# Decoder layer on eight cores: some weights cast straight into SBUF, constants issued at once, other scheduling numbers

## The chip, the cores and the metric

One Trainium2 chip, eight NeuronCores. Each core computes one of the eight batch elements, with nothing exchanged between the cores. The metric is the device time of the slowest core in microseconds; lower is better.

## The reference

One post-norm decoder layer on x of shape (8, 2048, 1024), float32. Cut to what is computed:

```python
z = x @ w_in
b_gate, c_gate, u, q, k, v, qi, ki, wi, gates = split(z)
y_a = b_gate * causal_depthwise_conv3(c_gate * u, conv_w)
ki = layer_norm(ki)
# indexer: each query keeps its 256 best keys
score = einsum("bqh,bqhs->bqs", wi, relu(einsum("bqhd,bsd->bqhs", qi, ki))), causal
sel = top_k(score, 256)
y_b = softmax(q @ k[sel] * 64 ** -0.5) @ v[sel]          # 8 heads, 2 kv heads
mix = sum(sigmoid(gates) * (stack([y_a, y_b]) @ w_branch)) @ w_o
h = layer_norm(alpha * x + mix)
out = layer_norm(alpha * h + relu(h @ w_up) ** 2 @ w_down)
```

## The kernel before

The sequence of 2048 rows is cut into 16 tiles of 128 and into 4 blocks `m` of 512. Everything is divided into units, tuples such as `("qi", j, m)`. `all_units` lists them in a nominal order; `parts_of` gives each unit's part on each engine (a cost, what it comes after, which PSUM banks it takes and frees); `Plan` (line 580) simulates this list greedily and so fixes the order of instructions on each engine. Of the parts that are ready an engine takes the one with the lowest rank, which is the unit's place in the list less its kind's entry in `LEAD` (line 568). Kinds in `URGENT` go ahead of all others. `BANKS` (line 570) says which of the eight banks a kind may take; kinds that it does not name take any. The engines then run their order blindly: an engine whose next unit is not ready waits, even where a later one is ready.

The phases, by what TensorE does:

- Start. GpSimd issues the loads `w_kw`, block 0 of the transposed x (four pieces), `w_qi`, `w_q`, `w_k`, `w_v` and blocks 1 to 3 of x, all cast from float32 to bfloat16 on the way. Before `w_qi` it waits for two pieces of block 0. SyncE waits for the same two pieces and then issues eight small constants (`ident`, ..., `convw`), which all count on one semaphore. VectorE's first unit, `const`, waits for that semaphore, so everything behind it on VectorE does too: `ki` (statistics of the indexer's keys, normed with GpSimd's `rstd`) and `kn`, after which TensorE may run the transposes `kit` and with them the indexer.
- Projections `ki`, `qi`, `q`, `k`, `v` of each block (line 852 is the matmul helper `project` for all 128x128 projections), the indexer for seven pairs of tiles (`ixa` line 905, the relu `rl` on ScalarE or VectorE, `ixb` line 922 into the banks `sacc`, `ixe` on VectorE), then ten steps of bisection `bis` per tile (a count on ScalarE or VectorE, a chain of tiny GpSimd operations), `mask`, and transposes `mk` (line 931).
- Attention of block m: `sc` (line 942), exp on ScalarE, the masking minimum on VectorE, `pv` (line 958) into the banks `acc`. The tiles `ptile` form a ring of six over all blocks in their order, so that block 1 must precede block 2.
- Gates (`ga`, `gb`; they need all projections done), convolution (`cc`, `cu`, `cb`). These fill TensorE beside the indexer and the attention. Gate values go out to DRAM (`g_scr`) and come back as `sgr`.
- Merge `pp` with `w_p`, output projection `wo` (line 994), first norm, then four groups of `up` and `down` (line 1020).

Weights used late reach SBUF in two steps in the kernel before. `PRE` (line 168) lists 40 GpSimd transfers, each half of an 8 KB-per-partition piece, which cast `w_p`, `w_o`, `w_dn` and `w_up` from float32 in DRAM to bfloat16 in DRAM at moments given by `pre_after`. Later SyncE loads the bfloat16 pieces. `w_p` (two pieces) and `w_dn` 0 to 2 are loaded when all masks are made, since they lie where the scores were.

`stats` (line 1156) and `residual` (line 1167) are the two norms' statistics: two residual halves, each as soon as its matmuls end, then two `bn_stats`, one aggregate.

Of the kernel before, what the change touches and what calls it, by code (L numbers as in the profile page):

```python
# [17 lines left out]
NF = DFF // 128  # L18
# [148 lines left out]

PRE = [(name, i) for name, n in (("w_p", 4), ("w_o", 4), ("w_dn", 16), ("w_up", 16)) for i in range(n)]


def pre_after(n):

    if n < 8:
        return "pool", ("bis", 3, n)
    if n < 24:
        return "pool", ("bis", 4 + 3 * (n - 8) // 4, 5)
    return "pe", ("cc", (n - 24) // 4, (n - 24) % 4)

# [178 lines left out]
def parts_of(u):  # L357
# [4 lines left out]
    def all_on(engine, units):  # L362
        return [(engine, x) for x in units]
# [117 lines left out]
    elif u == ("load", "w_p"):  # L481
        part("sp", 1.1, all_on("dve", masks_all()) + all_on("pool", pre_all("w_p")), lag=2.0, mb=1.0)
    elif u == ("load", "w_o"):
# [24 lines left out]
    elif kind == "pp":  # L508
        dc, m = u[1:]
        n = MERGE_AT[dc, m]  # L510
        after = [("sp", ("load", "w_p")), ("pe", ("pp",) + before(MERGE, n, 1))] + [("dve", ("ym", m, hp)) for hp in range(4)] + [("dve", ("cb", j, m)) for j in range(4)]
        part("pe", 8 * mm(512), after, take=[u + (0,), u + (1,)])
# [22 lines left out]
    elif kind == "wdn":  # L535
        q = u[1]
        part("sp", 0.55, all_on("pe", wdn_after(q)) + (all_on("dve", masks_all()) if q < 3 else all_on("pool", merge_all(["pp"])) if q == 5 else []) + all_on("pool", pre_all("w_dn")), lag=2.0, mb=0.56)
    elif u == ("load", "lnp2"):
# [7 lines left out]
    elif kind == "hr":  # L546
        t = u[1]
        part("sp", 0.55, [("dve", ("down", (t - 3) // 4, (t - 3) % 4))] if t > 2 else [("sp", ("lh", t))] + all_on("dve", [("wo", x) for x in range(NT)]), lag=2.0, mb=0.5)
    elif kind == "down":
        _, g, t = u  # L550
        part("pe", 64 * mm(512), all_on("dve", [("up", g, f) for f in range(NF)]) + all_on("sp", [("wdn", q) for q in range(8)]), take=[u + (0,), u + (1,)])
# [13 lines left out]
DMA_RATE = 0.18  # L565
WITH_PAIR = {2: (("attention", (0,)),), 4: (("attention", (2,)),), 5: (("attention", (3,)),), 7: (("projections", (2,)), ("projections", (3,)), ("attention", (1,)))}
AFTER_PAIRS = (("gates", ()), ("convolution", ()))
LEAD = {"sc": 300, "pv": 80, "ixa": 150, "rl": 150, "ixb": 150, "ga": 300, "gb": 300, "cc": 150, "cu": 150, "cb": 150, "q": -5, "k": -5, "v": -5, "qi": 5, "ki": 80, "kn": 80, "kit": 80, "pp": 20, "lh": 5, "ln": 5, "nb": 5, "hT": 5, "gw": -600, "up": -80}
SAME_SHAPE = 40
BANKS = {"sc": (0, 1, 2, 3), "ixl": (0, 1, 2, 3), "acc": (4, 6, 7), "sacc": (4, 5)}  # L570
URGENT = ("bis", "mask", "mk", "range", "ixe", "dn", "ym", "dw")
# [120 lines left out]
def declare(nc, counts, released, plan):  # L692
# [32 lines left out]
    k.out_d = nc.dram_tensor("out", [S, D], F32, kind="ExternalOutput").ap()  # L725
    k.pre = {name: nc.dram_tensor(name + "_b", [n, 128, 4096], BF16, kind="Internal").ap() for name, n in (("w_p", 2), ("w_o", 2), ("w_up", 8), ("w_dn", 8))}
    k.h_scr = nc.dram_tensor("h_scr", [S, D], F32, kind="Internal").ap()
# [422 lines left out]
def dve_program(k, units):  # L1150
# [16 lines left out]
    def residual(t, name, alpha, banks, loaded):  # L1167
        r = k.xr[t % 3]
        for half in range(2):
# [4 lines left out]
                                           in1=b.f32, op0=ALU.mult, op1=ALU.add).then_inc(*done.on(("res" + name, t, half)))  # L1174
            b.free(done, ("res" + name, t, half))

    for u in units:
# [218 lines left out]
        elif kind == "wo":  # L1396
            t = u[1]
            residual(t, "1", 2.0 * ALPHA, u, k.xr_in[t % 3].at(("in", t)))
            stats(k.xr[t % 3], k.st[t % 2], k.mv[t % 2], "1", t)
            v.wait_ge(*k.w_in_s["lnp1"].at("in"))  # L1400
# [46 lines left out]
def pool_program(k, units):  # L1447
# [14 lines left out]
    for u in units:  # L1462
# [94 lines left out]
def sp_program(k, units):  # L1557
# [8 lines left out]
    for u in units:  # L1566
        kind = u[0]
        if kind == "const":
            for piece in range(2):
                sp.wait_ge(*k.x_in[0][piece].at("in"))  # L1570
            for dst, src in ((k.ident, k.ident_d), (k.ident2, k.ident2_d), (k.ikg, k.ikg_d), (k.ikb, k.ikb_d), (k.triT, k.triT_d), (k.negtri, k.negtri_d), (k.pow2, k.pow2_d), (k.convw, k.convw_d)):
# [7 lines left out]
        elif kind == "gl":  # L1579
# [160 lines left out]
```

## Time and profile before

| | |
|---|---|
| median of 3 runs | 1137.6 us (1133.65 to 1268.12) |
| profiled execution, device time | 1137.53 us |
| its span, from the first to the last instruction, on the slowest core | 1136.5 us |
| spans of the eight cores | 1122.5 to 1136.5 us |
| mean granted TensorE clock of that core | 0.974 |
| TensorE busy | 1060.1 us, 93% |
| VectorE, ScalarE, GpSimd busy | 59%, 45%, 30% |

The device time is 1.0 us above the span. Busy time of TensorE holds matmuls at both levels of its clock, so a stretch can be fully busy and still lose time.

### The profile page before, as it was taken

The page shows a single profiled execution, that of the slowest core. Times are in us where ns is not written, and L with a number is a line of the kernel's source. Part 1 is how long each engine was busy: PE and PEld are TensorE (multiplying, and loading weights), DVE is VectorE, ACT ScalarE, POOL GpSimd, SP SyncE. Part 2 cuts the span into 40 slices and gives each one's busy share as a digit, 9 for nine tenths or more (in the row PEclk, how much of TensorE's full clock was granted, in tenths as well). Part 3 has the DMA queues.
Part 4 walks back from the last instruction along what each step waited for, and adds up shares of the span by engine and source line. Part 5 has one row for each costly group of instructions (what it writes and reads, how often), then busy time and mean ns, then how long its engine had stood idle before and what let it go on. Part 6 is the DMA issues. An engine that isn't in the chain of part 4 may idle for free.

```text
span 1136.5 us, 20768 instructions; the slowest of 8 cores (1122.5 to 1136.5 us)
## 1 busy us (share of the span) xinstructions
PE 1060.1 (93%) x6773; PEld 465.0 (41%) x6773; DVE 675.7 (59%) x1195; ACT 515.8 (45%) x715; POOL 340.2 (30%) x798
## 2 busy tenths in 40 slices
PE   3798999999999979998988999999999999999996
PEld 1343444344333434343333444444444444444443
DVE  0456967875887898887968968523322432342233
ACT  1376678896976784675722445500330033003200
POOL 5265646652430352002236955201000100110011
PEclk9898989999998999998999999999999999999999
DMA  9874448777287668956377877922441254125010
GB/s 118 136 93 58 57 57 168 149 149 171 112 156 122 84 76 123 210 122 199 100 224 239 281 268 233 309 96 75 149 151 71 75 175 158 39 74 186 1 56 38
DMA packets 35801, 152.19 MB, mean 134 GB/s; under 512 B 5360, under 2 KB 5616, under 8 KB 29424
## 3 DMA queue, kind: packets, MB, share of 16 engines
q1 hardware_dynamic: 28800, 115.59, 30.2%
q0 software_dynamic: 6896, 35.28, 24.4%
q8 instruction: 57, 0.93, 0.3%
q14 instruction: 48, 0.39, 0.1%
HBM read 152.57 MB, written 54.53 MB: 182 GB/s over the span
## 4 chain that ended last, share of the span: by engine, by line
PE 83%; issue 4%; DMA 4%; DVE 4%; ACT 2%; POOL 1%; SPq 0%; DVEq 0%; ACTq 0%; POOLq 0%
PE psum L852 43%; PE psum L1020 19%; PE psum L958 5%; PE psum L994 5%; PE psum L942 3%; PE psum L905 3%; PE psum L922 2%; DMA sgr<-g_scr 1%; DMA convw<-conv_w_t 1%; ACT ptile L1095 1%; ACT rtmp L1063 1%; DMA w_o<-w_o_b 1%; DMA xT<-x_t 1%; PE psum L1003 1%; PE psum L894 0%
## 5 line engine op out<-in xcount | busy, mean ns | idle before, releaser
L852 PE MATMUL psum<-mT,wup 128*128 128x512 bf16 x1024 | 223.1, 379 | 0.6 <-ACT rt L1146 0.6
L1020 PE MATMUL psum<-w_dn,upT 128*128 128x512 bf16 x1024 | 221.7, 379 | 0.0
L1146 ACT ACTIVATE rt<-psum 128x512 bf16<-128x512 f32 x128 | 76.3, 597 | 298.0 <-PE psum L852 297.9
L1095 ACT ACTIVATE ptile<-psum 128x1024 bf16<-128x1024 f32 (+3 forms) x160 | 135.9, 893 | 59.5 <-PE psum L942 59.3
L1020 PEld LDWEIGHTS psum<-w_dn,upT 128*128 128x128 bf16 x1024 | 100.2, 98 | 120.8
L852 PEld LDWEIGHTS psum<-mT,wup 128*128 128x128 bf16 x1024 | 99.8, 98 | 119.4 <-issue 0.7
L1420 DVE TENSOR_TENSOR upT<-rt 128x512 bf16<-128x512 bf16 x128 | 60.3, 476 | 137.3 <-ACT rt L1146 137.3
L1457 POOL TENSOR_SCALAR mv<-mv 128x1 f32<-128x1 f32 (+1 forms) x36 | 19.1, 530 | 404.0 <-DVE mv L1165 388.5
L1173 DVE SCALAR_TENSOR_TENSOR xr<-xr,psum 128x512 f32<-128x512 f32 x64 | 42.6, 682 | 139.8 <-PE psum L1020 137.3
L1299 DVE TENSOR_SCALAR_CACHE_REDUCE junk<-score,tk 128x512 bf16<-128x512 f32 (+6 forms) x70 | 107.7, 1539 | 25.0 <-POOL tk L1500 16.5
L852 PE MATMUL psum<-xT,w_gs 128*128 128x512 bf16 x512 | 121.7, 384 | 0.3 <-ACT sgs L1121 0.3
L1321 DVE TENSOR_TENSOR ptile<-ptile,maskT 128x1024 bf16<-128x1024 bf16 (+3 forms) x160 | 102.7, 675 | 16.3 <-ACT ptile L1095 16.3
L1078 ACT ACTIVATE junk<-score,tk 128x384 bf16<-128x384 f32 (+6 forms) x70 | 87.8, 1255 | 19.2 <-POOL tk L1506 6.9
L852 PE MATMUL psum<-xT,w_cv 128*128 128x512 bf16 x384 | 91.9, 385 | 2.4 <-ACT maskT L1086 0.9
L1063 ACT ACTIVATE rtmp<-psum 128x1024 bf16<-128x1024 f32 (+3 forms) x96 | 85.7, 916 | 11.2 <-PE psum L905 10.8
L1246 DVE TENSOR_SCALAR rtmp<-psum 128x1024 bf16<-128x1024 f32 (+3 forms) x56 | 60.1, 1078 | 26.1 <-PE psum L905 26.1
L852 PEld LDWEIGHTS psum<-xT,w_gs 128*128 128x128 bf16 x512 | 45.9, 98 | 67.8 <-issue 21.0
L1543 POOL TENSOR_TENSOR mT<-sgr 128x512 bf16<-128x512 f32 x32 | 42.9, 1346 | 83.4 <-DVE sgr L1393 83.4
L994 PE MATMUL psum<-w_o,mT 128*128 128x512 bf16 x256 | 60.2, 393 | 4.4 <-DMA w_o<-w_o_b 2.9
L958 PE MATMUL psum<-ptile,V 128*64 128x512 bf16 (+3 forms) x320 | 58.3, 366 | 4.2 <-DVE y_bT L1344 2.6
L942 PE MATMUL psum<-qT,kT 64*64 64x512 bf16 (+3 forms) x640 | 52.6, 371 | 9.3 <-ACT ptile L1095 8.7
L905 PE MATMUL psum<-kiT,qiT 64*64 64x512 bf16 (+3 forms) x608 | 52.0, 367 | 7.2 <-ACT rtmp L1063 4.1
(112 smaller groups left out, 1284.8 us busy)
## 6 DMA issues: line engine op xcount, KB each, us to landing
wup<-w_up_b SPq DMA_DIRECT2D x32, 1024.0 KB, 5.8
g_scr<-sgs SPq DMA_DIRECT2D x32, 512.0 KB, 6.5
sgr<-g_scr SPq DMA_DIRECT2D x32, 512.0 KB, 5.1
w_dn_b<-w_down POOLq DMA_DIRECT2D x16, 512.0 KB, 9.9
w_up_b<-w_up POOLq DMA_DIRECT2D x16, 512.0 KB, 7.7
w_dn<-w_dn_b SPq DMA_DIRECT2D x8, 1024.0 KB, 11.9
xr<-x SPq DMA_DIRECT2D x16, 512.0 KB, 6.1
h_scr<-nn SPq DMA_DIRECT2D x16, 512.0 KB, 5.9
```

The costliest lines, as they stand in the source:

```text
L852: i = nc.tensor.matmul(p, w(c), x[:, c, :], start=(c == 0), stop=(c == n - 1))
L905: i = nc.tensor.matmul(banks[e].f32[to:to + 64, 0:n], k.qiT[m % 2][64 * e:64 * e + 64, hh, q:q + 64], k.kiT2[64 * e:64 * e + 64, kc * 512: ...
L942: i = nc.tensor.matmul(banks[g].f32[64 * c:64 * c + 64, 0:n], k.kT[64 * g:64 * g + 64, j * 128 + 64 * c:j * 128 + 64 * c + 64], k.qT[m][64 ...
L958: i = nc.tensor.matmul(ps.of(("acc", m, hp, s)).f32[64 * g:64 * g + 64, 512 - n:512], k.ones if s else k.V[:, j, 64 * g:64 * g + 64], k.pt ...
L994: i = nc.tensor.matmul(b.f32, k.mT[m][:, c, (t % 4) * 128:(t % 4 + 1) * 128], k.w_o[half][:, c, :], start=(c == 0), stop=(c == NCH - 1))
L1020: i = nc.tensor.matmul(b.f32, k.upT[f][:, t * 128:(t + 1) * 128], k.w_dn[f // 4][:, f % 4, half * 512:(half + 1) * 512], start=(f == 0), s ...
L1063: nc.scalar.activation(out=k.rtmp[:, slot(i_, kc, hh), :, 0:n], in_=ps.both(("ixl", i_, kc, 2 * hh), n), func=AF.Relu).then_inc(*done.on(u))
L1078: nc.scalar.activation(out=k.junk[0][:, 0:n], in_=k.score[2 * (p % 2)][:, 0:n], func=AF.Sign, bias=sm[:, 8:9], scale=1.0, accum_out=sm[:, ...
L1095: nc.scalar.activation(out=k.ptile[:, a % RING, :, 0:n], in_=ps.both(u + (0,), n), func=AF.Exp, scale=0.125).then_inc(*done.on(("exp", m, ...
L1146: nc.scalar.activation(out=k.rt[n % 3], in_=ps.of(u).f32, func=AF.Relu).then_inc(*done.on(u))
L1299: nc.vector.tensor_scalar(out=k.junk[1][:, 0:n], in0=k.score[2 * (p % 2) + 1][:, 0:n], scalar1=sm[:, 8:9], scalar2=0.0, op0=ALU.is_ge, op1 ...
L1321: nc.vector.tensor_tensor(out=pt, in0=pt, in1=k.maskT[m % 2][:, j, 512 - n:512].unsqueeze(1).broadcast_to([128, 2, n]), op=ALU.min).then_i ...
```

## The change

- `w_p` (two pieces) and pieces 0 to 2 of `w_dn` leave `PRE`, which shrinks from 40 transfers to 30. GpSimd loads them from the float32 inputs straight into SBUF, casting on the way, in five transfers behind the same waits as before.
- SyncE issues the constants without waiting for x; GpSimd issues `w_qi` without waiting for x.
- `bn_stats` of a half is issued right behind that half's residual.
- The moments of `PRE`, the sequence of attention and projections among the pairs, `LEAD`, `SAME_SHAPE` and `BANKS` get other values.

```diff
-PRE = [(name, i) for name, n in (("w_p", 4), ("w_o", 4), ("w_dn", 16), ("w_up", 16)) for i in range(n)]
+PRE = [(name, i) for name, ns in (("w_o", range(4)), ("w_dn", range(6, 16)), ("w_up", range(16))) for i in ns]
 def pre_after(n):
-    if n < 8:
+    if n < 4:
         return "pool", ("bis", 3, n)
-    if n < 24:
-        return "pool", ("bis", 4 + 3 * (n - 8) // 4, 5)
-    return "pe", ("cc", (n - 24) // 4, (n - 24) % 4)
+    if n < 14:
+        return "pool", ("bis", n, 5)
+    return "pe", ("cc", (n - 14) // 4, (n - 14) % 4)
...
     elif u == ("load", "w_p"):
-        part("sp", 1.1, all_on("dve", masks_all()) + all_on("pool", pre_all("w_p")), lag=2.0, mb=1.0)
+        part("pool", 1.1, all_on("dve", masks_all()), lag=2.0, mb=2.7)
...
-WITH_PAIR = {2: (("attention", (0,)),), 4: (("attention", (2,)),), 5: (("attention", (3,)),), 7: (("projections", (2,)), ("projections", (3,)), ("attention", (1,)))}
-AFTER_PAIRS = (("gates", ()), ("convolution", ()))
-LEAD = {"sc": 300, "pv": 80, "ixa": 150, "rl": 150, "ixb": 150, "ga": 300, "gb": 300, "cc": 150, "cu": 150, "cb": 150, "q": -5, "k": -5, "v": -5, "qi": 5, "ki": 80, "kn": 80, "kit": 80, "pp": 20, "lh": 5, "ln": 5, "nb": 5, "hT": 5, "gw": -600, "up": -80}
-SAME_SHAPE = 40
-BANKS = {"sc": (0, 1, 2, 3), "ixl": (0, 1, 2, 3), "acc": (4, 6, 7), "sacc": (4, 5)}
+WITH_PAIR = {2: (("attention", (0,)), ("attention", (3,))), 3: (("projections", (2,)),), 4: (("attention", (2,)),), 5: (("projections", (3,)),)}
+AFTER_PAIRS = (("attention", (1,)), ("gates", ()), ("convolution", ()))
+LEAD = {"sc": 40, "ixa": 150, "rl": 150, "ixb": 150, "ga": 300, "gb": 300, "q": -600, "k": -600, "v": -600, "qi": -300, "ki": 5, "kn": 5, "kit": 5, "pp": -20, "wo": -40, "lh": 10, "ln": 10, "nb": 10, "hT": 10, "pre": -5, "gw": 40, "up": -5}
+SAME_SHAPE = 0
+BANKS = {"sc": (0, 1, 2, 3), "ixl": (0, 1, 2, 3), "acc": (5, 6, 7), "sacc": (4, 5, 6)}
...
-    def stats(r, st, mv, name, t):
-        for q in range(2):
-            v.wait_ge(*done.at(("res" + name, t, q)))
-            nc.vector.bn_stats(out=st[:, q * 6:(q + 1) * 6], in_=r[:, q * 512:(q + 1) * 512]).then_inc(*done.on(("st" + name, t)))
+    def stats(st, mv, name, t):
         v.wait_ge(*done.now())
...
             b.free(done, ("res" + name, t, half))
+            v.wait_ge(*done.now())
+            nc.vector.bn_stats(out=k.st[t % 2][:, half * 6:(half + 1) * 6], in_=r[:, half * 512:(half + 1) * 512]).then_inc(*done.on(("st" + name, t)))
...
         elif u == ("load", "w_qi"):
-            for piece in range(2):
-                p.wait_ge(*k.x_in[0][piece].at("in"))
             for j in range(4):
...
+        elif u == ("load", "w_p"):
+            p.wait_ge(*dve.all(masks_all()))
+            for s in range(2):
+                load(k.w_p[s], k.w_br_d[s].rearrange("p (h c n) -> p h c n", h=2, c=4), k.p_in)
+        elif kind == "wdn":
+            q = u[1]
+            p.wait_ge(*pe.all(wdn_after(q)))
+            p.wait_ge(*dve.all(masks_all()))
+            load(k.w_dn[q], k.w_down_d[q].rearrange("p (f n) -> p f n", f=4), k.w_dn_in[q])
...
         if kind == "const":
-            for piece in range(2):
-                sp.wait_ge(*k.x_in[0][piece].at("in"))
             for dst, src in ((k.ident, k.ident_d), (k.ident2, k.ident2_d), (k.ikg, k.ikg_d), (k.ikb, k.ikb_d), (k.triT, k.triT_d), (k.negtri, k.negtri_d), (k.pow2, k.pow2_d), (k.convw, k.convw_d)):
...
-        elif u == ("load", "w_p"):
-            sp.wait_ge(*dve.all(masks_all()))
-            sp.wait_ge(*k.pre_in["w_p"].all(pre_all("w_p")))
-            for s in range(2):
-                load(k.w_p[s], k.pre["w_p"][s].rearrange("p (h c n) -> p h c n", h=2, c=4), k.p_in)
```

## Rows read from the trace of the kernel before

**Rows 1.** Stretches: length, busy PE, PEld, DVE, ACT, POOL, clock, DMA share, GB/s:

```profile
0.00:37.00 37.00, 9.82 (x58) 4.86 (x59) 3.89 (x23) 3.04 (x4) 18.04 (x35) 0.91 0.94 130
37.00:335.00 298.00, 285.18 (x2451) 122.40 (x2450) 220.52 (x443) 228.09 (x343) 152.88 (x546) 0.96 0.64 117
335.00:510.00 175.00, 163.00 (x1195) 66.01 (x1194) 145.78 (x249) 118.60 (x146) 38.23 (x105) 0.97 0.74 121
510.00:740.00 230.00, 214.65 (x1282) 96.25 (x1279) 176.67 (x256) 108.14 (x125) 106.43 (x80) 0.97 0.71 233
740.00:1127.00 387.00, 387.00 (x1795) 175.45 (x1794) 124.06 (x219) 57.91 (x97) 23.11 (x30) 1.00 0.28 96
1127.00:1136.00 9.00, 0.49 (x3) 0.00 (x0) 4.81 (x7) 0.00 (x0) 1.54 (x2) 0.81 0.16 59
```

**Rows 2.** Timeline of TensorE, 0 to 47 us: start, length, operation, idle before it:

```profile
14.58 2.08 PE L865 MATMUL psum<-w_kw,xT 128*128 128x72 bf16 x32 [14.58 <-DMA xT<-x_t]
18.55 7.65 PE L852 MATMUL psum<-xT,w_qi 128*128 128x512 bf16 x24 [1.89 <-DMA w_qi<-w_qi]
36.91 0.59 PE L873 MATMUL psum<-ident,kn 128*128 128x128 bf16 x4 [10.71 <-DVE kn L1215]
37.29 3.39 PE L852 MATMUL psum<-xT,w_qi 128*128 128x512 bf16 x8
...
41.12 1.90 PE L852 MATMUL psum<-xT,w_q 128*128 128x512 bf16 x8
...
46.65 1.21 PE L865 MATMUL psum<-w_kw,xT 128*128 128x72 bf16 x32
```

**Rows 3.** SyncE's first issue (timeline); then a piece of the chain that ended last:

```profile
10.81 0.86 SPq L1572 DMA_DIRECT2D ident<-ident  x2
...
15.36 13.35 DMA convw<-conv_w_t
```

**Rows 4.** DMA queues, first 30 us: packets, MB, share; then stretches as in rows 1:

```profile
q0 software_dynamic: 1917, 3.39, 85.1%
q1 hardware_dynamic: 1152, 0.23, 5.9%
...
0.00:10.00 10.00, 0.00 (x0) 0.00 (x0) 0.12 (x2) 0.00 (x0) 3.13 (x9) 1.00 0.68 77
...
30.00:40.00 10.00, 3.09 (x11) 1.44 (x12) 3.00 (x11) 0.00 (x0) 3.30 (x4) 0.50 1.09 168
```

**Rows 5.** Timeline of GpSimd, 0 to 34 us:

```profile
11.26 2.12 POOL L1454 DMA_DIRECT2D w_qi<-w_qi  x4 [6.76 <-DMA xT<-x_t]
...
16.45 6.42 POOL L1454 DMA_DIRECT2D xT<-x_t  x12
```

**Rows 6.** Timeline, last 10 us, VectorE:

```profile
1128.21 1.28 DVE L1159 BATCH_NORM_STATS2 st<-xr 128x6 f32<-128x512 f32 x2
```

**Rows 7.** Issues near 435 us; landings of `w_cv`; use of `w_p`:

```profile
434.79 0.65 POOL L1454 DMA_DIRECT2D w_cv<-w_cv  x1 [1.23 <-PE psum L852]
...
435.37 0.79 SPq L1564 DMA_DIRECT2D w_p<-w_p_b  x2
...
DMA to landing us min/median/max: 8.5/11.7/18.2
...
L852 PE MATMUL psum<-y_aT,w_p x128: 379/379/631, 507.7 to 655.3; 128*128 128x512 bf16 x128
```

**Rows 8.** Timeline of TensorE, 86 to 93 us, around one wait:

```profile
90.06 0.43 PE L922 MATMUL psum<-rtmp,dw 64*64 64x128 bf16 x4 [3.35 <-issue]
```

**Rows 9.** Timeline of VectorE in the same place:

```profile
90.01 0.75 DVE L1299 TENSOR_SCALAR_CACHE_REDUCE junk<-score,tk 128x512 bf16<-128x512 f32 x1 [2.35 <-POOL tk L1506]
```

**Rows 10.** Stretches of 28 and 29 us, columns as in rows 1:

```profile
85.00:113.00 28.00, 22.84 (x178) 9.38 (x179) 18.34 (x65) 19.04 (x32) 16.40 (x54) 0.82 0.43 59
113.00:142.00 29.00, 26.36 (x246) 12.27 (x245) 25.98 (x59) 19.81 (x34) 17.84 (x57) 0.94 0.40 56
```

**Rows 11.** A stretch, instructions with `w_cv` alone: PE, PEld, POOL, clock, DMA, GB/s:

```profile
462.00:510.00 48.00, 24.15 (x103) 8.80 (x100) 0.00 (x0) 1.00 0.81 162
```

More of the change, by code:

```diff
@@ L510, in parts_of @@
         n = MERGE_AT[dc, m]
-        after = [("sp", ("load", "w_p")), ("pe", ("pp",) + before(MERGE, n, 1))] + [("dve", ("ym", m, hp)) for hp in range(4)] + [("dve", ("cb", j, m)) for j in range(4)]
+        after = [("pool", ("load", "w_p")), ("pe", ("pp",) + before(MERGE, n, 1))] + [("dve", ("ym", m, hp)) for hp in range(4)] + [("dve", ("cb", j, m)) for j in range(4)]
         part("pe", 8 * mm(512), after, take=[u + (0,), u + (1,)])
@@ L536, in parts_of @@
         q = u[1]
-        part("sp", 0.55, all_on("pe", wdn_after(q)) + (all_on("dve", masks_all()) if q < 3 else all_on("pool", merge_all(["pp"])) if q == 5 else []) + all_on("pool", pre_all("w_dn")), lag=2.0, mb=0.56)
+        if q < 3:
+            part("pool", 0.6, all_on("pe", wdn_after(q)) + all_on("dve", masks_all()), lag=2.0, mb=1.36)
+        else:
+            part("sp", 0.55, all_on("pe", wdn_after(q)) + (all_on("pool", merge_all(["pp"])) if q == 5 else []) + all_on("pool", pre_all("w_dn")), lag=2.0, mb=0.56)
     elif u == ("load", "lnp2"):
@@ L550, in parts_of @@
         _, g, t = u
-        part("pe", 64 * mm(512), all_on("dve", [("up", g, f) for f in range(NF)]) + all_on("sp", [("wdn", q) for q in range(8)]), take=[u + (0,), u + (1,)])
+        part("pe", 64 * mm(512), all_on("dve", [("up", g, f) for f in range(NF)]) + all_on("pool", [("wdn", q) for q in range(3)]) + all_on("sp", [("wdn", q) for q in range(3, 8)]), take=[u + (0,), u + (1,)])
         tt = 4 * g + t
@@ L725, in declare @@
     k.out_d = nc.dram_tensor("out", [S, D], F32, kind="ExternalOutput").ap()
-    k.pre = {name: nc.dram_tensor(name + "_b", [n, 128, 4096], BF16, kind="Internal").ap() for name, n in (("w_p", 2), ("w_o", 2), ("w_up", 8), ("w_dn", 8))}
+    k.pre = {name: nc.dram_tensor(name + "_b", [n, 128, 4096], BF16, kind="Internal").ap() for name, n in (("w_o", 2), ("w_up", 8), ("w_dn", 8))}
     k.h_scr = nc.dram_tensor("h_scr", [S, D], F32, kind="Internal").ap()
@@ L1398, in dve_program @@
             residual(t, "1", 2.0 * ALPHA, u, k.xr_in[t % 3].at(("in", t)))
-            stats(k.xr[t % 3], k.st[t % 2], k.mv[t % 2], "1", t)
+            stats(k.st[t % 2], k.mv[t % 2], "1", t)
             v.wait_ge(*k.w_in_s["lnp1"].at("in"))
@@ L1424, in dve_program @@
             residual(tt, "2", ALPHA, u, k.hr_in[tt % 3].at(("in", tt)))
-            stats(k.xr[tt % 3], k.st[tt % 2], k.mv[tt % 2], "2", tt)
+            stats(k.st[tt % 2], k.mv[tt % 2], "2", tt)
             v.wait_ge(*k.w_in_s["lnp2"].at("in"))
@@ L1528, in pool_program @@
                 p.wait_ge(*pe.at(event))
-            src = {"w_p": k.w_br_d, "w_o": k.w_o_d, "w_up": k.w_up_d, "w_dn": k.w_down_d}[name]
+            src = {"w_o": k.w_o_d, "w_up": k.w_up_d, "w_dn": k.w_down_d}[name]
             rows = slice(64 * (i % 2), 64 * (i % 2) + 64)
@@ L1608, in sp_program @@
             sp.wait_ge(*pe.all(wdn_after(q)))
-            if q < 3:
-                sp.wait_ge(*dve.all(masks_all()))
-            elif q == 5:
+            if q == 5:
                 sp.wait_ge(*pool.all(merge_all(["pp"])))
```

## The prediction

> **What bounds the kernel.** I read first the page's busy shares, then the busy time by stretch, then the waits and timelines of the places where TensorE is not busy. TensorE bounds the kernel, but not evenly [rows 1]. From 740 to 1127 us it is busy without a gap at full clock: 387 us of feed-forward that nothing in this diff can shorten. All that can move lies in front. In the first 37 us it is busy 9.8 us, so 27.2 us are idle. From 37 to 740 us it is busy 285.2 + 163.0 + 214.7 = 662.9 of 703 us: 40 us idle. The granted clock there is 0.96 to 0.97; taking each shortfall times its stretch, (0.04 x 298) + (0.03 x 175) + (0.03 x 230) = 24 us is what was lost to the lower level, 1.2 GHz, at most, as part of it was idle anyhow. So idle plus clock is a pool of at most 64 us in the middle, spread over many small waits, and 27 us in one place at the start. The last matmul ends near 1127.5, 9 us before the span does.
>
> The start is the one place where a single cause can be read [rows 2, 3]. TensorE gets x at 14.58, waits 1.89 us for `w_qi`, does 24 matmuls by 26.2, and then sits 10.71 us until VectorE's `kn`. VectorE was not slow: it had been standing at `const` until 28.8, because the last constant, issued at 15.36 behind the wait for x, took 13.35 us to land. The granted clock over 30 to 40 us is 0.50, the lower level [rows 4], and the next eight matmuls took 3.39 us where the same eight take 1.90 a little later [rows 2].
>
> **Constants at once.** Their eight issues took from 10.81 to past 15.36, about 5.5 us [rows 3]. Issued from about 1 us they are all issued by 6.5, and with the slow landing of 13.35 us on top they are in by 20 at the latest; with a lighter DMA load by about 10. `ki` ends on TensorE at 14.58 + 2.08 = 16.7, so VectorE can begin its statistics between 16.7 and 20 rather than at 29. From 28.8 to the transposes at 36.91 the chain took 8.1 us (two small copies, statistics, `dw` and the power on GpSimd, `kn`). Would GpSimd be free for it? Its issues ended at 16.45 + 6.42 = 22.9 with 6.76 us of standing before `w_qi` [rows 5]; without that they end at 16.1. So `kit` can run at 16.7 + 8.1 = 24.8 to 28.1. The three `qi` end at about 26.2, and the plan, whose times for these units hardly change, should again put `kit` behind them. The 10.71 us shrink to between 0 and 2. With no such gap the lower clock behind it should be absent: 3.39 - 1.90 = 1.5 us more. Sum 10.7 + 1.5 = 12.2 us, at most 14 if `w_qi` is also there 1.89 us sooner.
>
> **What is late next.** The second block of x. The software queue had moved 3.39 MB after 30 us [rows 4]; `w_kw`, block 0, `w_qi`, `w_q`, `w_k`, `w_v` and block 1 are, in bfloat16, 0.15 + 1.05 + 1.05 + 1.05 + 0.52 + 1.05 = 4.87 MB, so at 168 GB/s block 1 is in at 30 + 1.48/0.168 = 38.8 us. TensorE's second `ki` needs it and ran at 46.65 [rows 2]; moved ahead by 12.2 it would want to run at 34.4 and must wait. What the queue can gain is the slack of its first 10 us, where its engines were 0.68 busy: not more than 3 us, less about 1.5 us for the constants, whose queue took 5.9% of 30 us of the engines [rows 4] and which now run beside block 0. I take block 1 at 37.5 us. The start then gives 46.65 - 37.5 = 9.1 us; its bounds are 0 (below) and 12.2. The shares say that the engines were never full in the first 10 us, so I stay near the upper end.
>
> **Statistics behind each half.** At the end, after the last matmul, VectorE does the residual half and two `bn_stats` of 1.28 us together [rows 6]. The first half's now runs while TensorE works on the second, which takes 32 of its matmuls, nearly 7 us, and covers it. Saved once, at the very end: 0.64 us, 0.6 with the added wait. Elsewhere VectorE waits for TensorE, and it counts for nothing.
>
> **Weights by the straight way.** Ten issues of about 0.6 us leave GpSimd's bisection stretch and five come behind the masks. The bisection is covered by gates on TensorE, so this gives 0. The five loads write 5.2 MB; before, SyncE's loads of the same pieces were issued from 435 us on. At 168 GB/s they need 31 us, and `w_p` is first used at 507.7 us [rows 7], 72 us later. Cost 0, unless they meet the convolution's weights (a rival below).
>
> **The other sequence.** The ring of `ptile` keeps attention 0, 1, 2, 3 in that order under both sets of numbers, and gates still need all projections. Counting the lists by hand, gates keep a rank near 690 and attention 1 one behind them, near 900, so both kernels fill the indexer with gates first and run attention beside the convolution. So the large picture should stay. Two things differ. `q`, `k`, `v` are held back by 600 ranks and `qi` by 300, which leaves fillers for later stalls; and the indexer's sums may take three banks, not two. One stall shows what a third bank is for: TensorE stands 3.35 us at `ixb` [rows 8] while VectorE, which must empty a bank, waits 2.35 us for the bisection, until 90.0 [rows 9]. The clock over that stretch is 0.82, so up to 0.18 x 28 = 5 us went to the lower level, part of it idle [rows 10]. Of 3.35 to 8.35 us I take 3 us as gained, since a third bank removes only this kind of wait. Bounds: 0 to the whole pool of 64 us on the good side; on the bad side the worst stretch repeated, below.
>
> **Sum.** 1137.5 (span 1136.5 plus 1.0, equal to the median 1137.6 within 0.1) - 9.1 - 0.6 - 3 = 1124.8: 1125 us. Its own range is 1113 to 1135.
>
> **Rivals.**
>
> *The sequence recovers half of the middle.* Idle and clock between 37 and 740 us are 64 us at most; if fillers held back meet the stalls, half of it, 32 us, goes: 1125 + 3 - 32 = 1096. For it: every one of those waits is a mismatch between a fixed order and real times, with independent work always at hand. Against it: new numbers make new mismatches. Chance 0.28.
>
> *The start gives little.* The constants are many small packets: 1152 of the 3069 in the first 30 us, for 0.23 of 3.62 MB [rows 4]. If the engines share by packets rather than by bytes, block 0 and block 1 are both later by up to 1152/3069 of 14.6 us, 5.5 us, and the start gives 9.1 - 5.5 = 3.6 us, or nothing with no slack to regain: 1130 to 1134, middle 1132. For it: the constants' last landing took 13.35 us beside a full software queue [rows 3]. Against it: their queue had 5.9% of the engines' time, 1.8 us in all [rows 4]. Chance 0.12. The Trainium skill, DMA: Bandwidth & Descriptors, section Queues, rings and completion order, states that each DMA engine takes turns between the queue rows that have work, packet by packet, which speaks against issuing the constants beside the block that TensorE waits for; by that rule this rival's 1132 is what comes out. The trace of before shows the late landing that it implies, but not the order of turns.
>
> *Fillers are spent or locked up (the side of slower).* Gates may not begin before the last projection, and `q`, `k`, `v` now rank last. If the plan leaves the third and fourth blocks' projections late, the indexer from 113 to 170 us runs without filler, as from 85 to 113, where TensorE was 22.84 us busy at clock 0.82, so 18.7 us of full-speed work in 28 [rows 10]. The next stretch did 26.36 x 0.94 = 24.8 in 29. That is 6 us short for each such stretch, 10 us for the two up to 170; if it lasts to 335 us, where stretches now lose nearly nothing and each would lose 9, three of them make 37 us. 1125 + 10 = 1135 to 1125 + 37 = 1162; middle 1148. It decides against the change from 13 us of such loss. Chance 0.12.
>
> *The convolution's weights queue behind the casts.* The last `w_cv` was issued at 434.79, just before SyncE's loads at 435.37 [rows 7]; these now go into the same software queue. Should they come first, 5.2 MB at 168 GB/s are 31 us, plus its own landing of 11.7, against some 27 us until the fourth slab of the convolution starts (a slab is 96 matmuls, and 103 of them lie behind 462 us [rows 11]): 16 us of standing TensorE, 1141. It needs the masks to be ready before the third convolution slab is done. Chance 0.08. Here the Trainium skill, SBUF — State Buffer, section SBUF: two separate sides, adds that GpSimd cannot write descriptors while VectorE holds the shared port; the issues at 434.79 took 0.65 us on GpSimd beside a busy VectorE, so the trace shows no such standing.
>
> **Chances and range.** The forecast has 0.40. A result under 1115, more than 2% faster, is the first rival and the lower edge of the forecast: 0.28 + 0.06 = 0.34. Over 1160, more than 2% slower, is the upper part of the third rival and what I have not seen: 0.07. Within 2% the rest, 0.59. Two per cent is about what a measurement of this kernel can tell from no change. The range of 1096 to 1148 leaves out half of the first rival (0.14) at the bottom and about half of the third at the top.
>
> **What would show each step.** The wait of TensorE for `kn` gone from the list of waits, `kit` near 26 us and the second `ki` near 37 us, waiting for `xT`. VectorE's first copy before 20 us. One `bn_stats` between the last residual and the aggregate. Idle of TensorE from the second `ki` to 740 us still 35 to 40 us, the clock still 0.96 to 0.97 there. `w_p` landed well before its first matmul. The feed-forward still 387 us without a gap. The prediction is wrong if the attention or indexer stretches change their idle time by more than 15 us either way, or if TensorE waits for `w_cv`.

## The result, and the profile after

The changed kernel takes 1120.29 us (median of 4 runs, 1119.17 to 1121.61) against 1136.59 us for the kernel before, timed beside it. One of the four runs of the kernel before, at 1268.12 us, was in a slower state of the chip; the ratio leaves it out. The ratio is 0.9863 [0.9845, 0.9881]: 15.6 us less, 1.4%. That is within the 2% band, inside the forecast's own range of 1113 to 1135, 4.7 us below its 1125.

Stretches of the profiled execution after (span 1120.6 us on core 3; columns as in [rows 1]; the last three answer to [rows 10] and [rows 4]):

```profile
0.00:37.00 37.00, 18.27 (x124) 8.23 (x124) 7.20 (x27) 7.80 (x10) 18.03 (x35) 1.00 0.96 141
37.00:335.00 298.00, 285.40 (x2511) 122.49 (x2512) 229.70 (x475) 232.55 (x349) 146.79 (x540) 0.98 0.51 112
335.00:510.00 175.00, 161.87 (x1236) 65.38 (x1235) 146.18 (x238) 127.82 (x156) 38.94 (x105) 0.98 0.58 88
510.00:740.00 230.00, 216.96 (x1177) 99.97 (x1178) 156.01 (x243) 82.53 (x99) 105.01 (x81) 0.97 0.75 245
740.00:1110.00 370.00, 370.00 (x1716) 167.72 (x1714) 125.57 (x216) 57.31 (x96) 23.11 (x30) 1.00 0.30 97
85.00:113.00 28.00, 27.65 (x276) 13.45 (x275) 22.87 (x46) 24.02 (x42) 19.06 (x69) 1.00 0.11 21
0.00:10.00 10.00, 0.00 (x0) 0.00 (x0) 0.12 (x2) 0.00 (x0) 8.63 (x20) 1.00 0.66 86
40.00:50.00 10.00, 10.00 (x101) 4.88 (x100) 4.47 (x26) 3.83 (x5) 3.52 (x5) 0.75 0.99 154
```

The first 37 us hold 18.27 us of TensorE instead of 9.82. From 37 to 740 us TensorE idles 12.6 + 13.1 + 13.0 = 38.8 us, much as before (40); but taking shortfalls as the prediction did, (0.02 x 298) + (0.02 x 175) + (0.03 x 230) = 16.4 us lie below full clock instead of 24. The stretch that stood at 22.84 us busy and clock 0.82 in [rows 10] is now full.

Timeline of TensorE after, answering to [rows 2], and at its end one wait much later in the same run:

```profile
15.69 2.08 PE L868 MATMUL psum<-w_kw,xT 128*128 128x72 bf16 x32 [15.69 <-DMA xT<-x_t]
18.72 8.21 PE L855 MATMUL psum<-xT,w_qi 128*128 128x512 bf16 x24 [0.95 <-DMA w_qi<-w_qi]
26.77 0.39 PE L876 MATMUL psum<-ident,kn 128*128 128x128 bf16 x4
26.99 1.89 PE L855 MATMUL psum<-xT,w_qi 128*128 128x512 bf16 x8
...
39.30 2.08 PE L868 MATMUL psum<-w_kw,xT 128*128 128x72 bf16 x32 [4.39 <-DMA xT<-x_t]
...
539.73 0.44 PE L961 MATMUL psum<-ptile,V 128*64 128x512 bf16 x2 [4.09 <-DVE sgr L1395]
```

The wait of 10.71 us for `kn` is gone. The second `ki` runs at 39.30, not 46.65, and stands 4.39 us for `xT` first. With that idle comes the lower clock: the granted clock is 0.61 from 36.7 to 43.5 us and 0.75 over 40 to 50 us, and this `ki` takes 2.08 us where it took 1.21.

VectorE after, its first copy and its tail [rows 6]:

```profile
18.06 0.30 DVE L1186 COPY maskT<-triT 128x128 bf16<-128x128 bf16 x2 [16.79 <-DMA convw<-conv_w_t]
...
1113.09 0.69 DVE L1173 SCALAR_TENSOR_TENSOR xr<-xr,psum 128x512 f32<-128x512 f32 x1 [5.35 <-PE psum L1023]
1113.88 0.69 DVE L1177 BATCH_NORM_STATS2 st<-xr 128x6 f32<-128x512 f32 x1
1114.68 0.21 DVE L1165 BATCH_NORM_AGGREGATE mv<-st 128x2 f32<-128x12 f32 x1
```

One `bn_stats` stands between residual and aggregate. From the start of the last residual to that of the aggregate it is 1.59 us; before it was 1.98 us. The whole tail, from the last matmul to the end of the span, went from 9.4 to 8.0 us; what took the other 1 us no run here tells.

The use of one weight tile gives dates to the phases. All gates, before and after, as groups of `w_gs`:

```profile
L852 PE MATMUL psum<-xT,w_gs x512: 376/379/634, 166.9 to 334.7; 128*128 128x512 bf16 x171
```
```profile
L855 PE MATMUL psum<-xT,w_gs x512: 376/379/390, 151.6 to 319.2; 128*128 128x512 bf16 x171
```

Read so, the first gate comes 15.3 us sooner, the last gate 15.5, the first `down` 14.6 (726.0 against 740.6), and the feed-forward lasts 386.6 us as before. So in the profiled executions the gain is complete at the first gate: 7.35 us by the second `ki`, 8 us more between it and the gates (over all eight cores the means are 7.3 and 8.3). The attention and the merge give nothing net. The longest wait of TensorE there is the one for `sgr` at 539.73 us.

### The profile page after: what moved, and what is told of

It reads as the page before. It is cut to its first block, busy times and chain, and to the rows that moved or that the text cites. A ratio compares the mean times of both kernels' runs of the same rounds, so it can differ in the third digit from the quotient of the medians.

```text
span 1120.6 us, 20722 instructions; the slowest of 8 cores (1104.3 to 1120.6 us)
## 1 busy us (share of the span) xinstructions
PE 1055.5 (94%) x6773; PEld 465.0 (41%) x6773; DVE 669.0 (60%) x1203; ACT 508.0 (45%) x707; POOL 333.4 (30%) x793
## 4 chain that ended last, share of the span: by engine, by line
PE 81%; DMA 6%; issue 4%; POOL 3%; DVE 3%; ACT 2%; SPq 0%; DVEq 0%; POOLq 0%; ACTq 0%
PE psum L855 42%; PE psum L1023 20%; PE psum L961 5%; PE psum L997 4%; PE psum L945 3%; DMA sgr<-g_scr 3%; PE psum L908 3%; DMA xT<-x_t 2%; PE psum L925 2%; ACT ptile L1098 1%; DVE sgr L1395 1%; POOL tk L1504 1%; DMA w_gs<-w_g 1%; PE psum L1006 1%; DVE st L1177 1%
## 5 line engine op out<-in xcount | busy, mean ns | idle before, releaser
L1459 POOL TENSOR_SCALAR mv<-mv 128x1 f32<-128x1 f32 (+1 forms) x36 | 15.0, 417 | 415.8 <-DVE mv L1165 395.8
L1422 DVE TENSOR_TENSOR upT<-rt 128x512 bf16<-128x512 bf16 x128 | 58.0, 456 | 132.7 <-ACT rt L1149 131.1
L1323 DVE TENSOR_TENSOR ptile<-ptile,maskT 128x1024 bf16<-128x1024 bf16 (+3 forms) x160 | 93.2, 618 | 22.8 <-ACT ptile L1098 22.8
L1502 POOL TENSOR_SCALAR tk<-tk 128x1 f32<-128x1 f32 x140 | 38.2, 273 | 73.2 <-ACT junk L1081 32.8
```

What stands on the lines that cost most here:

```text
L1323: nc.vector.tensor_tensor(out=pt, in0=pt, in1=k.maskT[m % 2][:, j, 512 - n:512].unsqueeze(1).broadcast_to([128, 2, n]), op=ALU.min).then_i ...
```

## The experiments

**The start, on the kernel before.** Three kernels take the two waits out singly and together. The edit of `e1_const`; `e2_wqi` removes the same loop with `p.wait_ge` from GpSimd ahead of `w_qi`, `e3_both` removes both:

```diff
-    for piece in range(2):
-        sp.wait_ge(*k.x_in[0][piece].at("in"))
```

> The kernel before with one edit: SyncE issues the constants without waiting for x. Theory A (the wait that costs is VectorE's on the late constant): VectorE's first copy moves from 28.8 us to under 20, the 10.7 us wait of TensorE for kn goes, GpSimd still stands before w_qi and ends its issues at 22.9, so dw starts at 23 rather than 19.9 and kit at about 30; then block 1 of x is the next wait, the second ki at 38 to 40 us against 46.65. Time 7 us less, 1130. Rival R (constants beside x cost as much as they give): no change, 1137.

> The kernel before with only the wait for x ahead of the w_qi loads out. VectorE still stands for the last constant, which is issued behind x and now competes with a fuller software queue, so it lands at 30 us or later. Theory A: no gain, -1 to +3 us against before. If the w_qi wait were what held the start (rival), 3 us or more less.

> The kernel before with both start waits out, constants and w_qi, nothing else. Theory A: the start of the changed kernel, second ki at 39.3 us, waiting about 4 us for block 1; everything behind it in the order of before; 7 to 8 us less than before, 1129. Rival S (the sequence gives the gain, the start only moves the wait): 3 us or less.

Ratios: `e1_const` 0.9954 [0.9934, 0.9974], `e2_wqi` 1.0028 [1.0009, 1.0048], `e3_both` 0.9934 [0.9911, 0.9957]. Timelines of TensorE in the three:

```profile
29.15 0.58 PE L873 MATMUL psum<-ident,kn 128*128 128x128 bf16 x4 [5.49 <-DVE kn L1215]
...
39.50 1.21 PE L865 MATMUL psum<-w_kw,xT 128*128 128x72 bf16 x32
```
```profile
38.61 0.58 PE L873 MATMUL psum<-ident,kn 128*128 128x128 bf16 x4 [16.37 <-DVE kn L1215]
```
```profile
25.38 0.38 PE L873 MATMUL psum<-ident,kn 128*128 128x128 bf16 x4 [1.18 <-DVE kn L1215]
...
36.61 1.30 PE L865 MATMUL psum<-w_kw,xT 128*128 128x72 bf16 x32 [3.09 <-DMA xT<-x_t]
```

The constants are the cause of the stall, and the two edits are not independent. With `w_qi` alone issued at once, the constants land still later (VectorE's first copy at 30.49 instead of 28.8) and TensorE stands 16.37 us for `kn`; the kernel is slower. With the constants alone, `kn` still costs 5.49 us, since the wait before `w_qi` holds GpSimd. Together they move the second `ki` by 10.0 us, and the time by 7.5 us. Part of the difference is a later wait of TensorE, that of [rows 8]: it was 3.35 us and is 7.07 us here (see the third bank, below).

**The start, on the kernel after.** `e7_after_waits_back` puts both waits back.

```diff
+    for piece in range(2):
+        sp.wait_ge(*k.x_in[0][piece].at("in"))
...
+    for piece in range(2):
+        p.wait_ge(*k.x_in[0][piece].at("in"))
```

> The changed kernel with its two start waits put back (constants and w_qi wait for two pieces of x); the plan and all orders as in the changed kernel. Theory A: the start is worth the 7 to 8 us that it was worth in the kernel before: 1120 + 8 = 1128. Theory P (the order was made for a start without the waits, so later units are late too): more than 10 us, 1131 or over.

Ratio 0.9927 [0.9889, 0.9965]. TensorE there:

```profile
35.05 0.58 PE L876 MATMUL psum<-ident,kn 128*128 128x128 bf16 x4 [11.55 <-DVE kn L1217]
```

The stall is back, and 0.9927 - 0.9863 = 0.0064, 7.3 us, is what the start is worth in the changed kernel, close to the 7.5 us on the kernel before. (Its runs spread from 1125.2 to 1129.0 us and the profiled one is the lowest, so this size is good to some 5 us only.)

**Is the queue of x the next limit?** `e8_x1_first`, from after, issues `w_k` and `w_v` behind block 1 of x.

```diff
+            if m == 1:
+                load(k.w_k, k.w_k_d.rearrange("p (c n) -> p c n", c=NCH), k.w_in_s["w_k"])
+                load(k.w_v, k.w_v_d.rearrange("p (c n) -> p c n", c=NCH), k.w_in_s["w_v"])
...
-            load(k.w_k, k.w_k_d.rearrange("p (c n) -> p c n", c=NCH), k.w_in_s["w_k"])
-            load(k.w_v, k.w_v_d.rearrange("p (c n) -> p c n", c=NCH), k.w_in_s["w_v"])
```

> The changed kernel; the loads of w_k and w_v (0.52 MB) stand behind block 1 of x in GpSimd's queue instead of ahead of it. If block 1's place in the queue is what is late next: at 160 GB/s it lands 3.3 us earlier, the 4.4 us wait of the second ki shrinks to about 1, 3 us less than the changed kernel: 1117. If something else stands behind it (rival): 1120.

Ratio 0.9855 [0.9832, 0.9878], no change against after. Its TensorE:

```profile
34.82 1.20 PE L868 MATMUL psum<-w_kw,xT 128*128 128x72 bf16 x32 [1.33 <-DMA xT<-x_t]
...
44.57 1.21 PE L868 MATMUL psum<-w_kw,xT 128*128 128x72 bf16 x32 [3.06 <-DMA xT<-x_t]
```

Block 1 is there 4.5 us sooner; the third `ki` then stands 3.06 us for block 2. The stall moved one block along, and nothing was won: here the block that stands behind in the software queue is the next late one.

**The other parts, each alone on the kernel before.** `e5_weights` takes only the weights part (30 casts, five straight loads); `e4_sequence` only the numbers of `WITH_PAIR`, `AFTER_PAIRS`, `LEAD`, `SAME_SHAPE` and `BANKS`. The core of the first edit, then of the second:

```diff
-PRE = [(name, i) for name, n in (("w_p", 4), ("w_o", 4), ("w_dn", 16), ("w_up", 16)) for i in range(n)]
+PRE = [(name, i) for name, ns in (("w_o", range(4)), ("w_dn", range(6, 16)), ("w_up", range(16))) for i in ns]
...
+        elif u == ("load", "w_p"):
+            p.wait_ge(*dve.all(masks_all()))
+            for s in range(2):
+                load(k.w_p[s], k.w_br_d[s].rearrange("p (h c n) -> p h c n", h=2, c=4), k.p_in)
```
```diff
-BANKS = {"sc": (0, 1, 2, 3), "ixl": (0, 1, 2, 3), "acc": (4, 6, 7), "sacc": (4, 5)}
+WITH_PAIR = {2: (("attention", (0,)), ("attention", (3,))), 3: (("projections", (2,)),), 4: (("attention", (2,)),), 5: (("projections", (3,)),)}
...
+SAME_SHAPE = 0
+BANKS = {"sc": (0, 1, 2, 3), "ixl": (0, 1, 2, 3), "acc": (5, 6, 7), "sacc": (4, 5, 6)}
```

> The kernel before with only the weights part of the change: w_p and w_dn 0 to 2 cast straight into SBUF, PRE of 30 at its new moments; the start waits, the statistics and all scheduling numbers as before. Theory A: the transfers are hidden either way, 1 us or less of change, 1138. Rival T (this part carries the middle's gain): 6 us less, 1131. Theory P (what counts is the order that the plan happens to make; its own end is 1114.2 us here against 1114.0 for the kernel before): 1138 as well.

> The kernel before with only the scheduling numbers of the change: sequence among pairs, LEAD, SAME_SHAPE, BANKS. Theory A: the start of before (27 us idle), and 6 to 7 us less in the middle, between idle and clock: 1130. Rival T (the middle's gain comes with the weights' straight way or by the shifted start): under 2 us of change, 1136.

`e5_weights`: 0.9950 [0.9935, 0.9966], 5.7 us less. `e4_sequence`: 1.0132 [1.0107, 1.0157], 15 us more. Gates of the first and of the second, then the stretch from 100 to 170 us of the second (it held 64.83 us of TensorE at 0.93 before):

```profile
L855 PE MATMUL psum<-xT,w_gs x512: 376/379/634, 161.6 to 327.5; 128*128 128x512 bf16 x171
...
PE psum L855 <- DMA w_cv<-w_cv: 5.6, 2, 2.9
```
```profile
L852 PE MATMUL psum<-xT,w_gs x512: 376/379/631, 188.3 to 348.2; 128*128 128x512 bf16 x171
...
100.00:170.00 70.00, 59.18 (x564) 27.15 (x565) 50.40 (x111) 54.01 (x83) 37.40 (x144) 0.90 0.23 40
```

The part that I held to be worth nothing gives 5.3 us before the first gate and 7.2 us by the last gate (327.5 against 334.7), and even pays 5.6 us of waiting for `w_cv` on the way. With the numbers alone TensorE is emptier from 100 to 170 us, and the gates start 21 us later. That the fillers `q`, `k` and `v`, held back, are what is missing there is how I read it; no run takes it apart. Whatever the sequence gains, it gains only with the list of parts that it was chosen for. On that list it is small: waits back, statistics and weights are in, `e7_after_waits_back` stands at 0.9927 and `e5_weights` at 0.9950, so numbers and statistics together are worth 2.6 us, not to be told from zero by these intervals. But the numbers are no longer a loss of 15.

**The third bank.** `e6_after_old_banks`, from after:

```diff
-BANKS = {"sc": (0, 1, 2, 3), "ixl": (0, 1, 2, 3), "acc": (5, 6, 7), "sacc": (4, 5, 6)}
+BANKS = {"sc": (0, 1, 2, 3), "ixl": (0, 1, 2, 3), "acc": (4, 6, 7), "sacc": (4, 5)}
```

> The changed kernel with BANKS of before (acc 4, 6, 7; sacc 4, 5: two banks for the indexer's sums). Theory A, the step of the prediction: the third bank is worth 3 us, 1123. Theory P: the plan's own end is 1112.1 us with either, so 1120 within 3, with waits in other places.

Ratio 0.9920 [0.9891, 0.9949], some 6.5 us slower than after. Stretches and waits in it, then two of the stretches in after:

```profile
47.00:140.00 93.00, 90.08 (x886) 42.69 (x886) 69.82 (x194) 73.37 (x124) 55.42 (x200) 1.00 0.26 39
510.00:600.00 90.00, 83.82 (x574) 33.36 (x572) 68.77 (x103) 40.26 (x45) 25.11 (x19) 0.94 0.47 156
600.00:740.00 140.00, 134.40 (x697) 63.42 (x696) 102.02 (x148) 65.98 (x77) 76.59 (x58) 0.96 0.77 250
...
PE psum L855 <- DVE sgr L1395: 5.4, 2, 4.8
```
```profile
510.00:600.00 90.00, 77.97 (x449) 33.73 (x450) 61.62 (x97) 25.11 (x30) 33.73 (x27) 0.93 0.74 235
600.00:740.00 140.00, 138.98 (x729) 66.24 (x728) 94.39 (x146) 57.43 (x69) 71.28 (x55) 0.99 0.75 252
```

With two banks for `sacc` the indexer from 47 to 140 us is as full as in after (90.33 us, clock 1.00; before 84.58 us, clock 0.93), and the first gate is at 148.8, if anything sooner. So in the changed kernel the third bank is not what keeps the stall at 90 us away. The set of banks earns its 6.5 us after the last gate. From there to the first `down` the slowest core takes 413.2 us in `e6_after_old_banks` and 406.8 in after; in the kernel before it took 405.9, so the old banks cost this time only beside the new sequence. Of the two stretches shown it is the second in which after is fuller and faster. Which of the two entries does it, was not tried.

**The stall at 90 us was not a wait for a bank.** TensorE and VectorE in the kernel before, around the wait of [rows 8], and one of its DMA queues from 85 to 90 us; then TensorE in `e3_both`:

```profile
86.41 0.30 PE L922 MATMUL psum<-rtmp,dw 64*64 64x256 bf16 x4
...
90.68 0.29 DVE L1267 TENSOR_TENSOR score<-psum,negtri 128x128 f32<-128x128 f32 x1
...
q8 instruction: 1, 0.02, 2.0%
```
```profile
77.94 0.30 PE L922 MATMUL psum<-rtmp,dw 64*64 64x256 bf16 x4
85.32 0.43 PE L922 MATMUL psum<-rtmp,dw 64*64 64x128 bf16 x4 [7.07 <-issue]
```

The four matmuls at 86.41 and the four at 90.06 [rows 8] are the two halves of one `ixb` unit. All waits for semaphores of that unit stand ahead of its first matmul, and VectorE empties its next bank at 90.68, when TensorE has gone on. So neither a bank nor the bisection held it. `e3_both` has the same stall between the same two halves, sooner and longer. It is on all eight cores: 2.2 to 7.5 us in the kernel before, 3.2 to 7.1 in `e3_both`. In after, `e6_after_old_banks` and `e7_after_waits_back` no core has it: the casts of `w_p` gone and the new numbers together keep it away, with the waits at the start in or out. One part alone leaves a stall of this kind, inside a unit, on some cores: `e4_sequence`, which has the third bank, on four (2.1 to 4.3 us), `e5_weights` on two (3.0 us).

What it waits for, no semaphore shows. On each core of the kernel before and of `e3_both` one transfer of the queue that the profile calls `instruction` ends about 1 us before TensorE goes on. The DMA engines were 0.99 busy from 85 to 90 us then, with GpSimd's casts from DRAM to DRAM; in after, which issues none between 72 and 104 us, the share there is 0.00. TensorE's own instructions coming late behind the casts would fit all this. No run tests it.

**Why fewer casts save time.** Two kernels keep all 40 casts and only move four, those of `w_p`, out of the bisection's chain: `e10_wp_pre_later` puts them in a row near 311 us, `e12_wp_pre_spread` singly behind four `w_dn` casts. `e11_wo_pre_later` does the same with `w_o` in after.

At the end of `Plan`, first `e10_wp_pre_later` (`e11_wo_pre_later` reads "w_o" for "w_p" and 15 for 13), then `e12_wp_pre_spread`:

```diff
+late = [("pre", "w_p", n) for n in range(4)]
+pool[:] = [u for u in pool if u not in late]
+at = pool.index(("pre", "w_dn", 13)) + 1
+pool[at:at] = late
```
```diff
+pool[:] = [u for u in pool if u[:2] != ("pre", "w_p")]
+for n, x in enumerate((3, 5, 6, 7)):
+    pool.insert(pool.index(("pre", "w_dn", x)) + 1, ("pre", "w_p", n))
```

> The kernel before; the four GpSimd transfers that cast w_p from DRAM to DRAM stand behind the fourteenth of w_dn (about 290 us) instead of between the bisection steps at 62 to 73 us; all other orders and all transfers kept. Theory M (the issues, 0.65 us and 0.21 us of gap each between the steps of pair 1's bisection, lengthen that chain, and with it the stall at 86 to 92 us and the lower clock behind it): the last step of tile 3 is 4 x 0.86 = 3.4 us earlier, the 3.35 us wait goes or shrinks, 4 to 6 us less than before, as the weights part alone gave. Theory O (the weights part gained by another order that the plan came to): 1 us or less.

> The kernel before; the four casts of w_p from DRAM to DRAM leave pair 1's bisection, as in e10, but stand one each behind casts 3, 5, 6 and 7 of w_dn (about 150 to 200 us) rather than four in a row at 311 us. Theory M with the reason that e10 gave for its loss (four in a row lengthen the landing of the gate stores, and ScalarE and TensorE wait for these): the first gate matmul at 163 to 164 us as in e10 against 166.9, no stall at 340 us, 3 to 4 us less than before, 1133. If the shorter chain is worth nothing once the tail settles (rival): within 1 us of before, and the weights part's 6 us come from the order that its plan made.

> The changed kernel; its four transfers of w_o, now between the same bisection steps, stand behind the last of w_dn. Theory M says that pair 1's chain is another 3.4 us shorter; in the changed kernel TensorE has fillers there and waits only 2.1 us from 60 to 80 us, so 0 to 2 us less than the changed kernel: 1119. If 3 us or more go, the chain of bisection still sets the pace there.

Ratios: 1.0079 [1.0052, 1.0106], 1.0049 [1.0035, 1.0063], and for `e11_wo_pre_later` 0.9971 [0.9955, 0.9987] against 0.9863 of after. All three are slower than the kernel that they start from. GpSimd's chain in the kernel before, then `e10_wp_pre_later`: its gates, its late casts, ScalarE's and TensorE's wait, and landings of `g_scr<-sgs` (2.6/6.0/18.3 before):

```profile
61.95 0.65 POOL L1454 DMA_DIRECT2D w_p_b<-w_branch  x1 [0.23 <-issue]
...
65.44 0.62 POOL L1454 DMA_DIRECT2D w_p_b<-w_branch  x1 [0.22 <-issue]
```
```profile
L857 PE MATMUL psum<-xT,w_gs x512: 376/379/390, 163.6 to 331.1; 128*128 128x512 bf16 x171
...
311.28 1.94 POOL L1459 DMA_DIRECT2D w_p_b<-w_branch  x4
...
345.42 1.09 ACT L1126 ACTIVATE sgs<-psum 128x512 f32<-128x512 f32 x2 [17.46 <-DMA g_scr<-sgs]
...
346.64 0.64 PE L963 MATMUL psum<-ptile,V 128*64 128x512 bf16 x2 [14.65 <-ACT sgs L1126]
...
DMA to landing us min/median/max: 2.6/6.6/36.4
```

Two effects, of opposite sign, show apart. First, with the four casts out of the chain the first gate came at 163.6 and 163.8 instead of 166.9 (`e10`, `e12`). The shorter chain would be one reason: two bisection steps with a cast took 3.49 us (from 61.95 to 65.44), of which issue and the idle before it are 0.85. But the stall at 90 us shrank too, and that is most of it. In the mean over the eight cores the time from the second `ki` to the first gate fell by 3.7 and 3.6 us, the stall by 3.1 and 2.7 (from 4.0 to 0.9 and 1.3). That the length of the bisection reaches the first gate is not shown. Second, wherever the same 2 MB of DRAM to DRAM casts lie among the gates instead, the stores of gate values land later, at worst after 36.4 us (`e10`), 25.9 (`e12`) and 30.1 (`e11`), against 18.3 and, in after, 20.1. ScalarE then waits for the store before it may write `sgs` again, and TensorE waits for ScalarE. (Only a landing whose buffer is needed costs: in `e5_weights` the longest took 27.0 us and ScalarE did not wait for it.) The waits in `e11_wo_pre_later` and in `e12_wp_pre_spread`:

```profile
ACT sgs L1129 <- DMA g_scr<-sgs: 13.4, 1, 13.4
...
PE psum L966 <- ACT sgs L1129: 10.0, 1, 10.0
```
```profile
PE psum L909 <- ACT sgs L1125: 7.0, 1, 7.0
```

So casts can't be moved out of the chain for nothing, while ten that are not there at all made ScalarE wait for no store. In `e5_weights` the time from the second `ki` to the first gate is 4.7 us shorter in the mean over the cores, 3.3 us of it a shorter stall. What the rest of its 5.7 us is, the chain, the lighter traffic or the plan's other order, stays open.

**The wait for `sgr`.** `e9_wup_later`, from after, moves the first four `wup` loads of SyncE, 4 MB, past several reloads of gate values, to behind `gl(7, 0)`:

```diff
+sp = self.order["sp"]; late = [("wup", n) for n in range(4)]
+sp[:] = [u for u in sp if u not in late]
+at = sp.index(("gl", 7, 0)) + 1
+sp[at:at] = late
```

> The changed kernel; on SyncE the first four loads of w_up (4 MB) are issued behind the eighth gate load gl(7, 0) instead of ahead of gl(1, 0), every other order kept. If the 11 us that TensorE waits for sgr between 520 and 600 us come from these 4 MB ahead in the queue: the waits at 536 and 547 us (5.2 us) go, 1115. If the gate values' own traffic is the limit (the DMA engines are 0.96 to 0.99 busy there): no change, 1120.

Ratio 0.9934 [0.9910, 0.9958], 8 us slower than after. SyncE's issue and TensorE in it:

```profile
532.83 2.61 SPq L1578 DMA_DIRECT2D wup<-w_up_b  x4
...
554.68 1.07 PE L950 MATMUL psum<-qT,kT 64*64 64x512 bf16 x8 [13.80 <-DVE sgr L1400]
```

The wait of 4.09 us became one of 13.80 us: now a reload that stands behind the 4 MB in their new place is late. That the 4 MB hold up the reloads behind them fits both kernels; moving them made it worse. Spreading the four loads was not tried. No kernel here beats the changed one beyond its interval.

## Why the prediction was right or wrong

The total was right, 1125 against 1120.3, with some luck: the terms that were counted fell short by 2.8 us, and one that was put at nothing brought 5.7. What the runs put in their places: start 7.3 (predicted 9.1), weights 5.7 (predicted 0), statistics, sequence and banks 2.6 together (predicted 3.6); 7.3 + 5.7 + 2.6 = 15.6. The predicted sum was 12.7. The 2.6 is what is left over and no measurement of its own, so the sum closes by construction; and 5.7 was measured on the kernel before, not on the changed one.

- *Constants at once.* The mechanism was right throughout: VectorE's first copy at 18.06 (at most 20), `kit` at 26.77 (near 26), no wait for `kn`, and the second `ki` next in line, waiting for `xT`. The size was off. Block 1 gave a `ki` at 39.30, not 37.5. The slack of the first 10 us was not regained there, at a DMA share of 0.66 against the 0.68 of [rows 4]; but `e3_both`, with the same start, had the `ki` at 36.61, and over the eight cores the means are 38.6 and 37.1, so this miss is no larger than what executions differ by. And the second part of the term, the clock, was counted one way only: with the new wait of 4.39 us TensorE went back to the lower level, from about 38.2 us until 45.
- *The start gives little.* Its mechanism left a small trace: block 0 came at 15.69 instead of 14.58, 1.1 us later with the constants beside it (1.8 us in the mean over the eight cores). The Trainium skill, DMA: Bandwidth & Descriptors, section Queues, rings and completion order, says that each DMA engine takes turns between the queue rows packet by packet. The rival priced this by the packet counts of [rows 4] at up to 5.5 us over the two blocks. The traces agree in sign (also in `e2_wqi`, where constants beside a fuller queue land later), not in size.
- *Statistics.* 0.4 us instead of 0.6: what is left is a gap between residual and `bn_stats` that I had not counted.
- *Weights by the straight way, cost and gain 0: this step failed.* "The bisection is covered by gates on TensorE" does not hold before 166.9 us, when there are no gates yet, and the casts were priced as issues on GpSimd alone, not as traffic. Moving four of the ten out of the chain brought the first gate 3.1 to 3.3 us forward, and most of that was a shorter stall of TensorE while the casts' traffic ran, not 0.6 us per issue.
- *Third bank, 3 us: the reading of the stall was wrong.* [rows 8] and [rows 9] stand side by side in time, but VectorE's wait did not cause TensorE's: the stall lies inside one unit, where nothing waits for a bank. It is gone with two banks as with three, and the earlier start alone made it longer. The list of parts and the numbers together removed it; each alone left it on some cores. The time that the banks do save, 6.5 us beside the new sequence, lies where I gave nothing, after the last gate. With only 2.6 us for numbers, banks and statistics together, the other numbers gained nothing that could be told from zero.
- *"The large picture should stay"* held for the order of phases, but not for the time. I had taken the numbers as neutral on any list of parts; on the old one they cost 15 us. The rival *Fillers are spent* fits `e4_sequence`, in place (100 to 170 us), sign and size (10 to 37 us were forecast for it), but not the changed kernel.
- *`w_cv` behind the casts.* In `e5_weights` TensorE did wait for `w_cv`, 5.6 us against the 16 forecast. In after the mechanism is there without a price. GpSimd after, and landings of `w_cv`:

```profile
409.08 1.19 POOL L1456 DMA_DIRECT2D w_p<-w_branch  x2 [2.02 <-DVE junk L1312]
...
410.78 1.62 POOL L1456 DMA_DIRECT2D w_dn<-w_down  x3
...
428.80 0.57 POOL L1456 DMA_DIRECT2D w_cv<-w_cv  x1 [3.44 <-PE psum L855]
...
DMA to landing us min/median/max: 8.6/12.7/39.5
```

  The last `w_cv` stands behind the five casts and takes up to 39.5 us, to about 468; its first matmul comes near 474. The margin is 6 us.
- *Idle and clock in the middle.* From the second `ki` to 740 us, 36.5 us of idle (35 to 40 predicted), the clock 0.97 to 0.98 (0.96 to 0.97). The rival in which the sequence recovers half of the pool did not come: what was regained is some 8 us of clock, by the prediction's own way of taking it. The feed-forward is 386.6 us, as said.

## What to carry to other kernels

Check work that is "hidden behind" an engine in each stretch: ask what TensorE has to run there, and what else the same work loads, its traffic as well as its issues. Before a stall is put down to another engine that waits at the same time, look where it lies: one inside a unit, with no semaphore at that place, is not a wait for that engine. A removed stall should be priced up to the next late transfer, the clock lost in the new wait included. And scheduling numbers have no value of their own: judged apart from the list of costs and parts that they belong to, they can show the opposite sign.

## What the runs showed of the hardware

With casts from DRAM to DRAM on GpSimd's queue beside them, stores from SBUF that are issued on another queue land later: 2 MB more of them near the stores took the longest landing from 18.3 to 36.4 us at a median of 6.0 and 6.6. A mean hides this; it is one late transfer that stops ScalarE and then TensorE. The second surprise is that a short wait can cost twice: with 4.39 us of standing the granted clock fell to 0.50 and stayed there until about 45 us, 5.7 us behind the end of the wait, and the next 32 matmuls took 2.08 us, not 1.21. The third is the stall inside a unit: with casts filling the DMA engines (0.99 busy on the slowest core), every core stood 2.2 to 7.5 us between two matmuls that no semaphore parts, until about 1 us after a transfer of an `instruction` queue had ended.
